# Two blocks behind each norm computed from unnormalised inputs, moments by a stationary matrix, and 7 of 16 weight tiles loaded whole

**Profile.** How to read it: one execution, slowest core, us unless ns; L and a number is a source line. 1 busy time by engine, 2 the same in 40 slices (tenths; PEclk the granted TensorE clock), 3 DMA queues, 4 the chain that set the end, 5 groups by cost and what they waited for, 6 DMA issues and landing times.

```text
span 391.5 us, 13202 instructions; the slowest of 8 cores (382.3 to 391.5 us)
## 1 busy us (share of the span) xinstructions
PE 291.9 (75%) x6160; PEld 249.2 (64%) x6160; DVE 93.0 (24%) x342; ACT 58.6 (15%) x168; POOL 3.6 (1%) x14
## 2 busy tenths in 40 slices
PE   5999999976496668667766667755847667679981
PEld 2445744476395668667755667755847667579981
DVE  0031734300423232242000132200143113234003
ACT  1001122310032131221000002200002121133001
POOL 1000000000000000000000000000000000000000
PEclk9999999997588898899889569987859898899995
DMA  7999999999879999999999718999928999950001
GB/s 205 307 330 330 326 323 321 341 323 315 298 201 304 332 319 336 324 295 342 296 316 291 215 55 266 303 340 333 315 117 246 314 313 309 338 211 4 5 3 27
DMA packets 29622, 102.66 MB, mean 262 GB/s; under 512 B 4352, under 2 KB 4480, under 8 KB 29568
## 3 DMA queue, kind: packets, MB, share of 16 engines
q1 hardware_dynamic: 29568, 101.82, 81.6%
HBM read 101.55 MB, written 0.26 MB: 260 GB/s over the span
## 4 chain that ended last, share of the span: by engine, by line
PE 55%; issue 38%; DVE 3%; ACT 1%; DMA 1%; POOL 0%; POOLq 0%; SPq 0%; ACTq 0%; DVEq 0%
PE ps L522 35%; PE ps L544 7%; PE ps L590 7%; PE ps L645 1%; PE ps L646 1%; PE ps L564 1%; DVE x L454 1%; DMA raw<-stream 1%; PE ps L575 1%; DVE kt L446 1%; PE ps L626 1%; DVE kt L449 1%; PE ps L649 1%; POOL small L250 0%; DVE kt L430 0%
## 5 line engine op out<-in xcount | busy, mean ns | idle before, releaser
L522 PE MATMUL ps<-x,raw 128*64 128x66 f32 (+2 forms) x3584 | 132.4, 244 | 56.2 <-issue 45.1
L522 PEld LDWEIGHTS ps<-x,raw 128*64 128x64 f32 x3584 | 129.3, 157 | 59.5 <-issue 47.8
L522 PE MATMUL ps<-h,raw 128*64 128x68 f32 (+3 forms) x1920 | 68.5, 237 | 22.8 <-issue 22.8
L522 PEld LDWEIGHTS ps<-h,raw 128*64 128x64 f32 x1920 | 66.2, 150 | 24.6 <-issue 24.6
L311 ACT ACTIVATE v<-ps,table 128x68 f32<-128x68 f32 (+1 forms) x88 | 28.6, 406 | 127.6 <-PE ps L522 127.6
L468 DVE SCALAR_TENSOR_TENSOR v<-ps,table,v 128x68 f32<-128x68 f32 (+1 forms) x88 | 19.1, 280 | 104.1 <-ACT v L311 104.1
L544 PE MATMUL ps<-xt,raw 128*128 128x512 f32 x64 | 29.1, 618 | 4.4 <-DMA raw<-stream 4.4
L590 PE MATMUL ps<-raw,xt 128*128 128x512 f32 x64 | 28.4, 596 | 0.0
L544 PEld LDWEIGHTS ps<-xt,raw 128*128 128x128 f32 x64 | 12.7, 200 | 20.0 <-issue 15.7
L590 PEld LDWEIGHTS ps<-raw,xt 128*128 128x128 f32 x64 | 11.8, 190 | 13.5 <-issue 13.4
L473 DVE SCALAR_TENSOR_TENSOR v<-ps,table,v 128x68 f32<-128x68 f32 (+1 forms) x88 | 19.1, 279 | 0.8
(11 more groups left out here) (69 smaller groups left out, 99.8 us busy)
## 6 DMA issues: line engine op xcount, KB each, us to landing
raw<-stream SPq DMA_DIRECT2D x187, 512.0 KB, 9.0
xt<-stream SPq DMA_DIRECT2D x3, 512.0 KB, 9.6
xt<-stream SPq DMA_DIRECT2D x2, 256.0 KB, 4.4
raw<-stream SPq DMA_DIRECT2D x2, 256.0 KB, 4.8
own<-own_in SPq DMA_DIRECT2D x1, 344.0 KB, 12.8
wpool<-wpool_in SPq DMA_DIRECT2D x1, 256.0 KB, 17.6
out<-x SPq DMA_DIRECT2D x2, 128.0 KB, 2.1
table<-table_in SPq DMA_DIRECT2D x1, 228.0 KB, 17.7
```

Source lines behind the costliest of these rows:

```text
L522: made = pe.matmul(dst[half:half + HALF, j * T:j * T + n] if n <= T else dst[half:half + HALF, j * TU:j * TU + n], raw[:, SLOT[c], at + j ...
```

**Old kernel.**

| | us |
|---|---|
| two runs | 392.21 and 404.0, median 398.11 |
| the profiled execution's own time | 393.12 |
| its span, slowest core | 391.5 |
| spans of the 8 cores | 382.3 to 391.5 |
| granted TensorE clock of the cores | 0.795 to 0.910 |
| TensorE busy (6160 records of matmuls, as many of weight loads) | 291.9 |
| VectorE busy | 93.0 |
| ScalarE busy | 58.6 |
| mean of a 128x128 weight load's record, all in the attention part | 0.190 to 0.200 |

**Reference program.**

```python
def trunk(x):                                      # (1, 512, 1024), float32
    for l in range(2):
        if l == 0: m = attn_pool_mixer(x)          # ends in ... @ even_w_out
        else:
            b, c, hval = split(x @ odd_w_in, 3)    # 1024 x 3072
            m = (b * causal_dwconv3(c * hval)) @ odd_w_out
        x = layer_norm(1.414 * x + m, mix_ln_g[l], mix_ln_b[l])
        gu = causal_dwconv3(x @ ffn_w_up[l])       # 1024 x 5632
        g, u = split(gu, 2)
        f = (silu(g) * u) @ ffn_w_down[l]          # 2816 x 1024
        x = layer_norm(1.414 * x + f, ffn_ln_g[l], ffn_ln_b[l])
    return x

def layer_norm(x, g, b):
    mu = mean(x); var = mean((x - mu) ** 2)
    return (x - mu) * rsqrt(var + 1e-5) * g + b
```

**Change tried.**

`project` finishes the first half of the outputs for its last two chunks before the second half. The norm now makes zg, z times the norm's gain, with two further columns holding gain and bias; the first two blocks behind each of the first three norms multiply zg, not x. Their results are corrected on VectorE (`corrected`) by rstd, by -mean * rstd times the gain column's product, and by the bias column's product. The moments are taken with a stationary matrix of 1/1024 and z and its square as moving columns, which gives them on all partitions; the diagonal and its matmuls go. For three norms TensorE does this inside the first block, for the last behind the projection. In `blocks` and `project` 7 of 16 weight tiles are multiplied by one matmul of 128 output features; the others stay two halves. ScalarE's copy of c goes for two blocks.

```diff
...
 PIECE_AT = [sum(PIECES[:p]) for p in range(len(PIECES))]
 RING = 34
 BANKS = 4
+LAZY = 2
+TZ = T + 2
 ALPHA = float(4 ** 0.25)
 EPS = 1e-5
 NEG = -1e30
...
         def view(at, a, b):
             return v_flat[:, at * T:(at + a * b) * T].rearrange("p (a b n) -> p a b n", a=a, b=b)
-        z = kt_flat[:, 0:DC * T].rearrange("p (k n) -> p k n", n=T)
-        sq = kt_flat[:, DC * T:2 * DC * T].rearrange("p (k n) -> p k n", n=T)
+        zs = kt_flat[:, 0:2 * DC * T].rearrange("p (k a n) -> p k a n", a=2, n=T)
+        z, sq = zs[:, :, 0, :], zs[:, :, 1, :]
         short = kt_flat[:, 2 * DC * T:3 * DC * T].rearrange("p (k n) -> p k n", n=T)
+        mean, spread, rstd, mean_rstd = (kt_flat[:, (3 * DC + i) * T:(3 * DC + i + 1) * T] for i in range(4))
+        zg = pt[:, :, :, :].rearrange("p a b n -> p (a b n)")[:, 0:DC * TZ].rearrange("p (k n) -> p k n", n=TZ)
         conv = view(0, 2, 4)
         gate = view(8, 2, 2)
         c_sb = view(12, 2, 2)
         ch = view(16, 2, 2)
+        u = view(20, 2, 4)
         neg_max, prob_sum, prob_inv = small[:, 0:8], small[:, 8:16], small[:, 16:24]
-        mean, mean_sq, neg_var, var_eps, rstd = (small[:, 24 + i:25 + i] for i in range(5))
-        moments = small[:, 24:26]
-        neg_half, mean_col = small[:, 29:30], small[:, 30:31]
-        halo_mask = small[:, 32:32 + HALO]
+        halo_mask = small[:, 24:24 + HALO]
+        of_lazy = small[:, 32:32 + 8 * LAZY].rearrange("p (b i a) -> p b i a", b=LAZY, a=2)
         loaded = [sem(f"loaded{i}") for i in range(RING)]
         x_loaded = [sem(f"x_loaded{i}") for i in range(len(PIECES))]
...
                     mixed()
             def norm(n):
-                at = NORM_FROM[n]
-                r = T - at
+                at, c = NORM_FROM[n], COL_LN + n * 2 * DC
+                wide = [P, DC, T - at]
                 if n == 0:
                     dve.wait_ge(own_loaded, 16)
+                    dve.wait_ge(o_done, 1)
+                if n < 3:
+                    dve.tensor_copy(zg[:, :, T:TZ], table[:, c:c + 2 * DC].rearrange("p (a k) -> p k a", a=2))
                 for j in range(2):
                     if j == 0:
                         dve.wait_ge(half_done, n + 1)
...
                     dve.scalar_tensor_tensor(z[:, part, at:T], res, ALPHA,
                                              ps[:, ZB + j, 0:4 * T].rearrange("p (a n) -> p a n", n=T)[:, :, at:T],
                                              ALU.mult, ALU.add).then_inc(z_ready, 1)
+                    if n < 3:
+                        dve.wait_ge(z_ready, 2 * n + j + 1)
+                        dve.tensor_tensor(zg[:, part, at:T], z[:, part, at:T],
+                                          table[:, c + 4 * j:c + 4 * j + 4].unsqueeze(2).to_broadcast([P, 4, T - at]),
+                                          ALU.mult).then_inc(zg_ready, 1)
+                moments = ps[:, STAT, 0:2 * T].rearrange("p (a n) -> p a n", n=T)
                 dve.wait_ge(stat_done, n + 1)
-                dve.tensor_copy(moments[0:r], ps[0:r, STAT, 0:2]).then_inc(ln_step, 1)
+                dve.tensor_copy(mean[:, at:T], moments[:, 0, at:T]).then_inc(ln_step, 1)
                 dve.wait_ge(ln_step, 2 * n + 1)
-                dve.scalar_tensor_tensor(neg_var[0:r], mean[0:r], mean[0:r], mean_sq[0:r], ALU.mult,
-                                         ALU.subtract).then_inc(ln_step, 1)
+                dve.scalar_tensor_tensor(spread[:, at:T], mean[:, at:T], -1.0, mean[:, at:T], ALU.mult,
+                                         ALU.mult).then_inc(ln_step, 1)
                 dve.wait_ge(ln_step, 2 * n + 2)
-                dve.tensor_scalar(var_eps[0:r], neg_var[0:r], -1.0, EPS, ALU.mult, ALU.add).then_inc(eps_ready, 1)
+                dve.scalar_tensor_tensor(spread[:, at:T], spread[:, at:T], EPS, moments[:, 1, at:T], ALU.add,
+                                         ALU.add).then_inc(eps_ready, 1)
+                dve.tensor_tensor(z[:, :, at:T], z[:, :, at:T], mean[:, at:T].unsqueeze(1).to_broadcast(wide),
+                                  ALU.subtract).then_inc(centred, 1)
                 dve.wait_ge(rstd_ready, n + 1)
-                dve.tensor_scalar(diag[0:r, 0, 0:r], ident[0:r, 0:r], rstd[0:r], None, ALU.mult).then_inc(diag_ready, 1)
-                dve.tensor_scalar(diag[0:r, 1, 0:r], ident[0:r, 0:r], mean[0:r], rstd[0:r], ALU.mult,
-                                  ALU.mult).then_inc(diag_ready, 1)
-                dve.wait_ge(cast_done, n + 1)
-                wide = [P, DC, r]
-                dve.tensor_tensor(z[:, :, at:T], z[:, :, at:T], ps[:, CAST, 0:r].unsqueeze(1).to_broadcast(wide),
+                dve.wait_ge(centred, n + 1)
+                dve.tensor_tensor(z[:, :, at:T], z[:, :, at:T], rstd[:, at:T].unsqueeze(1).to_broadcast(wide),
                                   ALU.mult).then_inc(scaled, 1)
                 dve.wait_ge(scaled, n + 1)
-                dve.tensor_tensor(z[:, :, at:T], z[:, :, at:T], ps[:, CAST, T:T + r].unsqueeze(1).to_broadcast(wide),
-                                  ALU.subtract).then_inc(shifted, 1)
-                dve.wait_ge(shifted, n + 1)
-                c = COL_LN + n * 2 * DC
                 for d in range(4 if n == 3 else 0, DC):
                     dve.tensor_scalar(x[:, d, at:T], z[:, d, at:T], col(c + d), col(c + DC + d), ALU.mult,
                                       ALU.add).then_inc(gained, 1)
...
                 dve.tensor_tensor(x[:, :, at:HALO], x[:, :, at:HALO],
                                   halo_mask[:, at:HALO].unsqueeze(1).to_broadcast([P, DC, HALO - at]), ALU.mult
                                   ).then_inc(x_ready, 1)
+                dve.scalar_tensor_tensor(mean_rstd[:, at:T], mean[:, at:T], -1.0, rstd[:, at:T], ALU.mult,
+                                         ALU.mult).then_inc(mr_ready, 1)
+            def corrected(g):
+                n, i, at = LAZIES.index(g) // LAZY, LAZIES.index(g), FROM[g]
+                b = i % LAZY
+                dve.wait_ge(chunk_done, BLOCK_DONE[g])
+                dve.tensor_copy(of_lazy[:, b, :, :], banked(g)[:, :, T:TZ])
+                dve.tensor_tensor(u[:, b, :, at:T], banked(g)[:, :, at:T],
+                                  rstd[:, at:T].unsqueeze(1).to_broadcast([P, 4, T - at]), ALU.mult).then_inc(lazy_step, 1)
+                dve.wait_ge(lazy_step, 3 * i + 1)
+                dve.wait_ge(mr_ready, n + 1)
+                for k in range(4):
+                    made = dve.scalar_tensor_tensor(u[:, b, k, at:T], mean_rstd[:, at:T], of_lazy[:, b, k, 0:1],
+                                                    u[:, b, k, at:T], ALU.mult, ALU.add)
+                made.then_inc(lazy_step, 1)
+                dve.wait_ge(lazy_step, 3 * i + 2)
+                dve.tensor_tensor(u[:, b, :, at:T], u[:, b, :, at:T],
+                                  of_lazy[:, b, :, 1:2].to_broadcast([P, 4, T - at]), ALU.add).then_inc(lazy_step, 1)
+                dve.wait_ge(lazy_step, 3 * i + 3)
+                dve.tensor_tensor(u[:, b, :, at:HALO], u[:, b, :, at:HALO],
+                                  halo_mask[:, at:HALO].unsqueeze(1).to_broadcast([P, 4, HALO - at]), ALU.mult
+                                  ).then_inc(u_ready, 1)
             def taps(g, dst, src, n):
...
             def ffn(g0):
                 for g in range(g0, g0 + FFN_BLOCKS):
-                    taps(g, lambda i: conv[:, GLU[g] % 2, i, FROM[g] + 2:T], lambda i: ps[:, g % BANKS, i * T:(i + 1) * T], 4)
+                    if g in LAZIES:
+                        corrected(g)
+                    taps(g, lambda i: conv[:, GLU[g] % 2, i, FROM[g] + 2:T], lambda i: made_by(g)[:, i, 0:T], 4)
                     if g > g0:
                         glu(g - 1, g0)
                 glu(g, g0)
-            def banked(g):
-                return ps[:, g % BANKS, 0:4 * T].rearrange("p (a n) -> p a n", n=T)
             norm(0)
             ffn(UP0)
             norm(1)
             for g in range(CH0, B0):
-                dve.wait_ge(c_ready, g - CH0 + 1)
-                dve.tensor_tensor(ch[:, g % 2, :, 2:T], c_sb[:, g % 2, :, 2:T], banked(g)[:, 2:4, 2:T],
-                                  ALU.mult).then_inc(ch_ready, 1)
+                if g in LAZIES:
+                    corrected(g)
+                    dve.wait_ge(u_ready, LAZIES.index(g) + 1)
+                    c_of = made_by(g)[:, 0:2, 2:T]
+                else:
+                    dve.wait_ge(c_ready, g - CH0 - LAZY + 1)
+                    c_of = c_sb[:, g % 2, :, 2:T]
+                dve.tensor_tensor(ch[:, g % 2, :, 2:T], c_of, made_by(g)[:, 2:4, 2:T], ALU.mult).then_inc(ch_ready, 1)
                 taps(g, lambda i: short[:, 2 * (g - CH0) + i, 4:T], lambda i: ch[:, g % 2, i, :], 2)
             dve.wait_ge(conv_ready, CONV[B0])
             for g in range(B0, UP1):
...
             def wait_chunk(c):
                 pe.wait_ge(loaded[SLOT[c]], 16 * LAP[c])
```

(135 more changed lines are left out.)

**Estimate beforehand.** The weight stream at 330 GB/s was to become the bound, in place of TensorE's instruction arrival: 393 - 38 (stream ends earlier) - 4 (last norm) + 1 (remaining dips) = 352 us, range 336 to 372.

**After the run.** Run time went up by 98.1%.

The changed kernel takes 780.7 us (median of 11 runs, 777.2 to 798.8) against 394.7 us before (10 runs, 391.8 to 404.0): 1.981 times as long, 95% interval 1.975 to 1.988. The ratio is taken from the executions in which neither half of the chip was slowed; the profiled execution, 798.8 us, was one of the slowed ones.

A forecast was written before the change was run, and what follows sets the result against it.

The forecast's parts named there:

- The failed step: Weight chunks: removing 7 of 32 records takes a 512 KB chunk from 1.8 to about 1.4 us; stream needs 1.59.
- The rival that was named: Whole-tile weight loads not hidden: 0.19 us instead of 0.064 in 1204 passes, about 450 us; slower by over 2%, chance 0.06.
- The waits that it set against the cost: TensorE: 93 us of waits to fill, against 152 us more work from unhidden whole-tile loads.
- The lazy blocks and the norms: Norms: lazy blocks remove three 11.2 us waits and most of the diagonal's 7.3 us, helping the stream end 38 us earlier.
- the last norm, which was to gain 4 us: Tail behind the stream, about 40 us: some 4 us less in the last norm from diagonal, casts and single-column moments.
- the reading that the norms' pauses cost the stream: Weight stream at the norms: traffic dips to 201, 55 and 117 GB/s go when lazy blocks fill the norms.
- The corrections: VectorE, 24% busy, can hold the corrections of the lazy blocks, about 2.6 us per lazy block.
- The gaps as waits for instructions: TensorE during the weight stream: gaps after about 128 matmuls, 67.9 us, are waits for instructions that compete with the stream.

**Why the prediction was wrong.**

The prediction was 352 us; the kernel took 780.7 us, against 394.7 before. The main cause of the doubling is the 7 of 16 weight tiles multiplied whole, by one matmul of 128 output features in place of two halves of 64. Without them, the rest of the change kept, the kernel took 404.2 us; they alone, put into the kernel before, made it take 800.4 us.

**The failed step.** The prediction took a chunk of weights (eight 128 x 128 tiles) to cost 25/32 of what it cost before, since it has 25 matmul records in place of 32, and let the stream become the bound at 1.59 us per chunk. A record wasn't a unit of time. Two half tiles run side by side in the array, a pair of passes every 58 ns at full clock, so a record of a half costs 29 ns; a whole pass has no partner. Three costs came in its place:

- Load and multiplication of a whole pass went by turns at these 64 to 72 moving columns. With all tiles whole a pass took 0.212 us at half clock against 0.113 us for a pair of halves: 7 passes, 0.70 us per chunk.
- Each change between tiles of 64 and of 128 columns cost time of its own: 0.40 us per pair of changes at half clock, 3.5 pairs, 1.40 us per chunk. With the same whole tiles grouped to one pair per chunk the kernel fell from 780.7 to 617.9 us.
- The clock fell and didn't come back. At full clock a chunk took 2.34 us, at half clock 3.91. As an estimate, 172 chunks x 2.34 us and the other 780.7 - 172 x 3.91 = 108 us make 511 us. So some 116 us of the 386 come from passes and changes at full clock, and 270 us from the clock. Before, it fell at waits of 2 to 4 us too, and was back after some 4 to 7 us of halves, or 7 to 17 us around a norm (0.80 to 0.91 on the mean, which on cores 0, 1, 6 and 7 also has stretches at 0.81). In the changed kernel it fell on six cores 5 to 18 us into the mixed tiles of the first projection, with no wait, and on the other two at about 122 and 125 us. It rose in the mixed work only behind the moments' matmuls (a norm's mean and mean square), and not behind each of them, for 3 to 14 us. With the whole tiles alone in the kernel before, which takes its moments in the old way, it never rose. Idle time doesn't explain that: TensorE's records cover 97% of the span.

The Trainium skill (TensorE: Matmul & The Clock Gate, "What's actually happening") says that how busy TensorE has been recently sets its clock. The trace doesn't settle whether that holds here: the clock is at half while the records cover 97% of the span. Why the mixed tiles lose the clock, and why it doesn't come back in them, stays open.

**The rival that was named** had one of the three causes, an unhidden load of whole tiles. It priced that at 0.19 us for a whole pass in place of 0.064 us for two halves, 450 us in all, with 6% of the chances for a slower kernel. At full clock a whole pass started every 112 ns and a pair of halves every 61 to 63 (with the same whole tiles, grouped), so it priced the load too high, and it lacked the changes of width and the clock. The waits that it set against the cost did vanish.

**The lazy blocks and the norms.** Lazy blocks are the two behind a norm that multiply its input before it is normalised. The prediction let them fill the norms and end the stream 38 us earlier. Alone, with all tiles as halves, they brought nothing measurable: 404.2 against 400.2 us, ratio 1.027, interval 0.989 to 1.064. The step missed was the power on GpSimd that makes rstd, which nobody priced: 0.55 us on 70 x 1 values before, 11.5 us on 128 x 70 after. Two lazy blocks of halves don't cover it (TensorE waited 7.6, 9.6 and 9.4 us for x behind the three norms), and in the last norm, which was to gain 4 us, nothing does. With a square root and a reciprocal in its place, tiles as halves, the kernel took 362.9 us, 0.926 of before (0.920 to 0.932). That is 10.9 us above the 352 of the prediction, without any saving of records: the reading that the norms' pauses cost the stream was sound.

**The corrections.** VectorE held them, as predicted: 93 us busy before, 106.7 after, 13% of the doubled span. In the kernel of 362.9 us it was busy for 108.7 us, 30%, and TensorE didn't wait for x.

**The gaps as waits for instructions.** The prediction read TensorE's gaps, 67.9 us after every 128 or so records, as waits for its instructions, which fewer records would shorten. That wasn't tested apart. The instruction packets fell with the records, 48 to 38 for 6160 to 4876, some 257 records of both kinds per packet each time, but in the changed kernel TensorE never ran short. With one of 8 tiles whole, where records fell by 7% and the clock kept coming back, the kernel took 411.2 us beside 392.6, with the slow power in it.

**What to carry to other kernels.**

Don't count matmul records as time: two 64-column passes that share the array cost one, and with 64 to 72 moving columns a 128-column pass pays for its load, for the change of width on either side, and, when many do so, for a clock that falls and hardly comes back. If both widths are needed, group them; better, keep to one. Price every operation again when a layout change spreads its operand over all partitions and columns, above all a power on GpSimd.

**What the runs showed of the hardware.**

- The same mixed work ran at full clock for 10 us and more where it began at full clock (core 1 from 383 to 397 us, cores 4 and 5 from about 95 to 122 us), and stayed at 1.2 GHz for 200 us and more where it began at half. So a kernel of this kind has two speeds. It went to the slow one at waits of about 3 us, and also with no wait: core 1 after 18 us of mixed tiles at full clock, core 5 at 122.2 us, 1.9 us before its wait began.
- Grouped by width, the whole tiles kept the full clock on six cores for some 30 us, until a wait of 7.8 us; from then on that kernel too was at half but for 10 to 14 us behind the moments of norms 1 and 2 and 3 us in the last.
- With all tiles whole, weight loads 100% busy and no change of width inside a chunk, the clock was at half as well, from a wait at 134 us to the next norm's moments at 349 us (core 4, which had run at 0.81 before the wait).
- GpSimd's power: 10.9 to 12.0 us for 64 to 70 columns on 128 partitions, about 0.17 us a column; on one column 0.55 us.
